# GLA value projections swapped with the swish gate projections, head sums and states moved behind them

### What does this kernel compute?

```python
h = _rmsnorm(x, norm1)
gq, gk, gv, gr, glr, mq, mk, mv, mo, mi, mf = _split_proj(h @ w_in)
...
o_g = _head_rmsnorm(o_g, gla_norm) * jax.nn.silu(heads(gr, GLA_HEADS, GLA_DV))
...
h_m = _head_rmsnorm(jax.nn.sigmoid(heads(mo, M_HEADS, M_DH)) * h_m, m_norm)
mix = jnp.concatenate([o_g.reshape(B, L, GLA_V), h_m.reshape(B, L, M_W)], axis=-1)
x = x + mix.astype(x.dtype) @ w_out
y, conv_new = _conv_ffn(_rmsnorm(x, norm2), conv_st, w_g, w_u, conv_w, conv_b, w_d)
x = x + y
```

### What was edited?

In `PROJ` the four `gv` units now come before the four `gr` units. In the order, the `gv` units run with the mLSTM outputs (`mixed_m`), the prefix states and transposes follow at once, and the `gr` units stand between the head sums and the GLA outputs. The second pair's head sum and the sigmoid of the gates stand behind `gr3`, followed by a second `warm`; the first output halves (`mm_first`) come next, and three of the four mLSTM states behind the head scales.

```diff
--- before.py
+++ after.py
@@ -76,7 +76,7 @@
 SPLIT = [u for g in GROUPS for u in g]
 WBUF = GK + GATES
 PROJ = ("gk0", "gk1", "gate", "gq0", "gq1", "mv0", "mv1", "mv2", "mv3", "mk0", "mk1", "mk2", "mk3",
-        "mq0", "mq1", "mq2", "mq3", "mo0", "mo1", "mo2", "mo3", "gr0", "gr1", "gr2", "gr3", "gv0", "gv1", "gv2", "gv3")
+        "mq0", "mq1", "mq2", "mq3", "mo0", "mo1", "mo2", "mo3", "gv0", "gv1", "gv2", "gv3", "gr0", "gr1", "gr2", "gr3")
 JOBS = list(PROJ) + [f"out{d}" for d in range(KD)] + [f"{x}{f}" for f in range(NF) for x in ("ffg", "ffu")] \
     + [f"down{d}" for d in range(KD)]
 JOB = {x: i for i, x in enumerate(JOBS)}
@@ -133,13 +133,14 @@
 
     o += [("sigmoid", "mo")]
     for i in range(4):
-        o += own(f"gr{i}") + [("mixed_m", i)]
-    o += [("sigmoid", "gr"), ("warm",)] + [x for i in range(4) for x in own(f"gv{i}")] + [("head_sum", "m", 0), ("head_sum", "m", 1)]
-    o += [("prefix_s", 0), ("turn", "gv"), ("turn_late", "gv"), ("prefix_s", 1)] + [("head_root", "m", 0), ("head_root", "m", 1)]
-    o += [("head_scale", "m", 0), ("head_scale", "m", 1), ("state_m", 0), ("state_m", 1)] + [("mixed_g", p) for p in range(2)]
-    o += [("state_m", 2), ("head_sum", "g", 0), ("head_sum", "g", 1), ("head_root", "g", 0), ("head_root", "g", 1), ("state_m", 3)]
-    o += [("head_scale", "g", 0), ("head_scale", "g", 1)]
-    o += [("ffn",)] + [("mm_first", f"out{d}") for d in range(4)] + [("state_g", p) for p in range(2)]
+        o += own(f"gv{i}") + [("mixed_m", i)]
+    o += [("warm",), ("prefix_s", 0), ("turn", "gv"), ("turn_late", "gv"), ("prefix_s", 1)]
+    o += own("gr0") + [("head_sum", "m", 0), ("head_sum", "m", 1), ("mixed_g", 0)]
+    o += own("gr1") + [("head_root", "m", 0), ("head_root", "m", 1), ("head_scale", "m", 0), ("head_scale", "m", 1)]
+    o += [("mixed_g", 1), ("state_m", 0)] + own("gr2") + [("head_sum", "g", 0)] + own("gr3") + [("head_sum", "g", 1), ("sigmoid", "gr")]
+    o += [("warm",)] + [("mm_first", f"out{d}") for d in range(4)] + [("head_root", "g", 0), ("head_scale", "g", 0)]
+    o += [("head_root", "g", 1), ("head_scale", "g", 1)] + [("state_m", h) for h in range(1, H)] + [("ffn",)]
+    o += [("state_g", p) for p in range(2)]
     for d in range(4):
         o += [("mm", f"out{d}"), ("evac", f"out{d}")]
     o += [("state_out", p) for p in range(2)] + [("states_out",)]
```

### Where does the old version spend its time?

How to read it: one execution, slowest core, us unless ns; L and a number is a source line. 1 busy time by engine, 2 the same in 40 slices (tenths; PEclk the granted TensorE clock), 3 DMA queues, 4 the chain that set the end, 5 groups by cost and what they waited for, 6 DMA issues and landing times.

```text
span 423.0 us, 7779 instructions; the slowest of 8 cores (414.1 to 423.0 us)
## 1 busy us (share of the span) xinstructions
PE 400.6 (95%) x3102; PEld 384.9 (91%) x3102; DVE 200.6 (47%) x443; ACT 125.5 (30%) x247; POOL 69.1 (16%) x61
## 2 busy tenths in 40 slices
PE   1999989999999999989999999999999999999990
PEld 1999989999999999879889978999999999999990
DVE  1796164544455038965645547537455455500003
ACT  2455842743256541653012022112000000211110
POOL 1997000002000049451000000130000000000000
PEclk9999999999999999999999985999999999999997
DMA  8998692300303028333434050399998988848811
GB/s 194 328 268 232 153 290 74 99 2 2 99 2 102 0 56 255 102 115 133 150 105 146 1 169 31 110 261 296 317 320 253 275 264 264 259 151 269 275 54 57
DMA packets 20217, 69.09 MB, mean 163 GB/s; under 512 B 2706, under 2 KB 3510, under 8 KB 20182
## 3 DMA queue, kind: packets, MB, share of 16 engines
q1 hardware_dynamic: 18918, 66.77, 51.6%
q0 software_dynamic: 688, 1.22, 1.7%
q10 hardware_dynamic: 576, 0.61, 0.6%
HBM read 67.16 MB, written 1.43 MB: 162 GB/s over the span
## 4 chain that ended last, share of the span: by engine, by line
PE 86%; DMA 4%; ACT 3%; POOL 2%; issue 2%; DVE 1%; ACTq 0%; DVEq 0%; POOLq 0%
PE banks L513 34%; PE banks L498 10%; PE banks L539 7%; PE banks L540 7%; PE banks L541 7%; DMA xw<-in_xw 2%; DMA ring<-in_w 2%; PE banks L603 1%; PE banks L524 1%; PE banks L616 1%; PE banks L696 1%; PE banks L617 1%; PE banks L618 1%; POOL a_ks L394 1%; PE banks L630 1%
## 5 line engine op out<-in xcount | busy, mean ns | idle before, releaser
L513 PE MATMUL banks<-hw,ring 128*128 128x146 f32 x1168 | 152.0, 291 | 8.8 <-DMA ring<-in_w 8.8
L513 PEld LDWEIGHTS banks<-hw,ring 128*128 128x128 f32 x1168 | 149.3, 192 | 9.0 <-DMA ring<-in_w 8.8
L539 PE MATMUL banks<-p_w_hi,p_hT_hi 128*128 128x256 f32 (+1 forms) x280 | 81.2, 290 | 0.6 <-DVE p_hT_lo L1063 0.6
L540 PE MATMUL banks<-p_w_lo,p_hT_hi 128*128 128x256 f32 (+1 forms) x280 | 79.3, 283 | 0.0
L541 PE MATMUL banks<-p_w_hi,p_hT_lo 128*128 128x256 f32 (+1 forms) x280 | 79.0, 282 | 0.0
L539 PEld LDWEIGHTS banks<-p_w_hi,p_hT_hi 128*128 128x128 f32 x280 | 52.7, 188 | 1.1 <-issue 0.8
L540 PEld LDWEIGHTS banks<-p_w_lo,p_hT_hi 128*128 128x128 f32 x280 | 52.7, 188 | 0.2
L541 PEld LDWEIGHTS banks<-p_w_hi,p_hT_lo 128*128 128x128 f32 x280 | 52.7, 188 | 0.0
L498 PE MATMUL banks<-f_hid,ring 128*128 128x146 f32 x352 | 44.0, 287 | 0.0
L498 PEld LDWEIGHTS banks<-f_hid,ring 128*128 128x128 f32 x352 | 43.9, 189 | 0.0
L1023 ACT ACTIVATE f_ge<-f_c 128x146 f32<-128x146 f32 x22 | 7.2, 325 | 71.8 <-DVE f_c L1411 71.8
(11 more groups left out here) (322 smaller groups left out, 494.8 us busy)
## 6 DMA issues: line engine op xcount, KB each, us to landing
ring<-in_w SPq DMA_DIRECT2D x103, 512.0 KB, 5.7
ring<-in_xn SPq DMA_DIRECT2D x14, 512.0 KB, 5.8
ring<-in_xp SPq DMA_DIRECT2D x7, 512.0 KB, 10.3
m_masks<-in_masks SPq DMA_DIRECT2D x1, 657.0 KB
xw<-in_xw SPq DMA_DIRECT2D x1, 292.0 KB, 3.3
xw<-in_xw ACTq DMA_DIRECT2D x1, 292.0 KB, 8.4
out_y<-f_y SPq DMA_DIRECT2D x2, 146.0 KB, 3.9
out_y<-f_y ACTq DMA_DIRECT2D x2, 146.0 KB, 4.7
```

Source lines behind the costliest of these rows:

```text
L513: u = pe.matmul(out, ring[:, slot_of(("w", j)), k * P:(k + 1) * P], mov[:, k, :], start=n == 0, stop=n == KD - 1)
L539: pe.matmul(out, x_hi, w_hi, start=k == 0, stop=False)
L540: pe.matmul(out, x_hi, w_lo, start=False, stop=False)
```

### How fast was the old version?

| | before |
|---|---|
| median of 3 runs | 423.9 us (423.48 to 424.68) |
| profiled execution: its own time | 424.77 us |
| its span on core 6, the slowest | 423.0 us |
| spans of the 8 cores | 414.1 to 423.0 us |
| TensorE busy | 400.6 us, 95% |
| VectorE, ScalarE, GpSimd busy | 47%, 30%, 16% |
| mean granted TensorE clock, core 6 and core 3 | 0.977 and 0.996 |

### Faster or slower?

Run time went up by 5.8%.

The changed kernel takes 447.3 us (median of 4, 446.2 to 450.2) against 423.7 us of the kernel before (median of 4, 423.4 to 424.7): a ratio of 1.0576, interval 1.0533 to 1.062. It is slower by 24 us. The ratios in this document leave out executions in which one die of four cores was slower than the other, or the time well above the fastest of the same kernel; medians and counts use all.

What follows compares the result with a forecast made beforehand. The prediction took TensorE, at the clock it is granted, to bound the kernel. From 423.9 us it took off 6.8 us for the clock staying up and added 0.3 us for a late bank: 417.4 us, range 414.8 to 423.6.

Steps and rivals of the forecast that it cites:

- The clock stays up on all cores: In the reordered stage, gate units between the small products were to keep TensorE's granted clock from falling on any core.
- the longest light run: Longest unbroken run of small products ahead of a dense unit, forecast to fall from ten microseconds to about five.
- the ten microseconds before: On core 6 before, TensorE had only head sums, prefix states, transposes, state and mixed products; then its clock fell.
- The price of a fall: On core 6 before, clock 0.50 for 9.6 us and 0.67 for 6.2 us, costing some 6.8 us.
- the worst case: One core in eight still loses its clock, and the chain costs TensorE 1.5 us more: 425.4 us; slower, chance 0.12.
- 6.8 us come off the path: Time saved on the path if the stage slowed on core 6 ran at full clock: 6.8 us.
- The chain through sigmoid, table loads, root and scales: After the last gate unit, about 7.5 us, to be hidden behind about 9.3 us of TensorE work.
- The bank that VectorE would free late: During the chain behind the last gate unit, TensorE may lose 0.3 us on a bank freed late.
- The weight stream keeps its distance: Weight loads were to stay as far ahead as before, since eight slots are filled either way; no time added.

### Why was the prediction wrong?

The forecast was 417.4 us; measured were 447.3 us against 423.7 before. The main cause is the granted clock. In the changed kernel TensorE falls to half speed at the start of the finishing output matmuls (from 3.0 us ahead of them to 0.8 us behind, by core), comes back 3.4 to 5.4 us into them, and 3.9 to 8.4 us later goes to 0.81 of full speed, for the 160 us or so of dense work that follow. The same 672 feed-forward records took 83.95 us before and 100.80 us after; with the down projection and the output units the loss is 29 us, against 3.5 us gained ahead. With the three mLSTM states put back between the gate units, so that no such fall came, the kernel took 418.0 us beside 424.8 us of the one before.

- **"The clock stays up on all cores."** This is the step that failed. It held for the stage that was looked at: between the small products ahead of the last gate unit the clock was 1.00 on all cores, where seven of eight had 13 us or more at half speed before. It failed just behind, where every core fell between 258.6 and 264.4 us. The forecast counted the longest light run (small products, no dense unit among them) ahead of a dense unit and took it for five microseconds, ahead of the gates. It listed the 2.8 us of mLSTM states (3.1 measured) and 1.9 us of GLA states behind the halves only as work that hides the ScalarE chain, and did not ask of them what it had asked of the ten microseconds before. Core 1 fell at 261 us, in the middle of them. Length alone would not have told: on the same core the mixed outputs, prefix states and transposes ahead of the gates make a light run of 7.2 us (231.0 to 238.2 us), and there the clock held.
- **The price of a fall.** The forecast had one price, half speed for as long as it lasts. Here it was another: the 0.81 clock behind the return, with 170 us of dense matmuls ahead. No core of the profile of before had shown that level, so the sum had no term for it, and the worst case, 425.4 us, was 22 us short of what came.
- **"6.8 us come off the path."** The size was right, the version was not. With states 1 to 3 early, the gain was 1.65% of 424.8, or 7.0 us, and in its profile no core left 1.00 until its dense work was done. In the changed kernel the finishing outputs began 3.5 us earlier on core 1 than on core 6 of before.
- **The chain through sigmoid, table loads, root and scales.** Nearly right. From the end of the last gate unit, at 253.3 us on core 1, to the last scale at 261.5 us it took 8.2 us, where 7.5 were forecast, and TensorE came to the finishing outputs at 264.0. The bank that VectorE would free late was there: about 0.52 us on six of the eight cores, where 0.3 were forecast. Both are small beside the clock.
- **The weight stream keeps its distance.** Right: from the finishing outputs to the end of the down projection TensorE ran without a gap on all eight cores.

What is shown and what isn't. That the 0.81 stretch follows the fall, in this order of work, was shown from both sides. Without the fall 1 of 16 pairs of cores showed it; with the GLA state products of that same kernel issued five times over, which brought the fall back, 16 of 24 did, at 458.7 us. Those two ran on different chips, but on the chip of the first the changed kernel with the same repeated products, fall included, had 20 of 24. The fall wasn't parted from the light stretch that brings it. It isn't the restart of the weight stream: with the stream held back by several microseconds, 14 of 20 pairs still went to 0.81, and in the profile one of them did so with idle queues. It isn't too little rest: with 40 us at half speed ahead of the outputs 16 of 16 pairs went.

The place of the return counts. In the changed order with the first output halves put behind the states, the clock came back in the halves, and 6 of 24 pairs went, against 14 of 20 on the same chip with the return in the finishing outputs. The kernel before with its GLA states put ahead of the halves came back in the halves too, and 4 of 40 went, or 11 of 48 with the weight stream running through them: at that place the two orders don't clearly differ. Against the place as the whole cause stands one run: the kernel before with the GLA state products five times over had its return inside the finishing outputs, 0 of 20 pairs went, and it took 436.8 us. It ran on a chip on which no kernel with the changed order ran. So whether the changed order matters beyond the place at which it lets the clock return stays open.

One regularity was found afterwards and not tested. From the profiles of the ten kernels whose clock fell (the two of the comparison and eight of the experiments), the two cores of a pair were compared in the time at which each came back to full speed. Where they came back within 0.75 us of each other, 9 of 10 pairs went to 0.81; between 0.75 and 2.3 us, 8 of 19; above, none of 9. It does not account for the orders: of the pairs within 2.3 us, 17 of 21 went in the kernels with the changed order and none of 8 in those with the order of before. And no run made a pair come back together or apart on purpose.

As to the level: the Trainium skill, page "TensorE: Matmul & The Clock Gate", Part 1, tells of a peak-current limiter that holds a die at 13/16 of the clock, 81.2%, once three of its cores run dense matmuls, for as long as the load lasts. The level agrees with the 0.81 of these rows, and it stayed for about 160 us, up to the last microseconds of the load. The condition and the reach do not: in the kernel before, eight cores ran dense matmuls for over 130 us at 1.00, and in one execution of the changed kernel two cores of a die stayed up (0.991 and 0.983) while the other two went (0.921 and 0.922). The measurement decides.

### What carries over to other kernels?

A small product moved behind a dense one as filler for another engine's chain isn't free on TensorE: look at every light run of a few microseconds that the new order makes, not only at the one that it breaks up, and above all at the last one ahead of the longest dense stretch. Its length alone doesn't say whether the clock stands it, so read the clock there. Here three states of 1 us each, between the gate units or in one run behind the halves, were the difference between 418 and 447 us. And time such an order on all cores and several times, with the clock of each core read beside it: one pair of cores at a lower clock sets the time.

### What did the runs show of the hardware?

- A third level of the granted clock, 0.81, beside 1.00 and 0.50. At it the spacing of the records of the 146-column matmuls was 100.80 / 672 = 150.0 ns, against 83.95 / 672 = 124.9 ns at full speed. Once there, a core stayed there for 159 to 164 us in the profiles, until the last five microseconds of its dense work or its end.
- The level comes to two neighbouring cores at once, 0 and 1, 2 and 3, 4 and 5, or 6 and 7, not to a die. In one execution of the changed kernel cores 0 and 1 had mean clocks of 0.991 and 0.983 and cores 2 and 3 of the same die 0.921 and 0.922. In the profiles both cores of a pair went to 0.81 within 0.25 us of each other, each counted from its own start, and left it so.
- The clock falls without any gap on TensorE: core 1 of the changed kernel fell at 261.0 us, 3.3 us into back-to-back small matmuls of 128, 18 and 16 rows, with 4.15 us of dense output halves just ahead.
- It is a matter of chance that the order of work shifts: 7% of pairs in the kernel before (11 of 160, in 10 of 40 executions), 94% in the changed kernel (15 of 16, in 4 of 4).
- Moving work can cost more than adding it: the kernel before with 7.6 us of repeated small matmuls lost 3.1%, the changed kernel, with no matmul added, 5.8%.
